# Two neighbouring heads' scores on the two row halves of TensorE, and weight units on three banks instead of four

**Profiler page.** How to read it: one execution, slowest core, us unless ns; L and a number is a source line. 1 busy time by engine, 2 the same in 40 slices (tenths; PEclk the granted TensorE clock), 3 DMA queues, 4 the chain that set the end, 5 groups by cost and what they waited for, 6 DMA issues and landing times.

```text
span 1231.7 us, 21210 instructions
## 1 busy us (share of the span) xinstructions
PE 1184.2 (96%) x8014; PEld 1086.2 (88%) x8014; DVE 743.3 (60%) x1080; ACT 588.4 (48%) x801; POOL 85.1 (7%) x119
## 2 busy tenths in 40 slices
PE   2999999999999999999989999999999999999997
PEld 1898899999898889899879888999999988999896
DVE  3776766685745465545458767668675544645554
ACT  4545444555454355444545544545554544544442
POOL 4000001320000000000010000023100000000000
PEclk9999999999999999999999999999999999999999
DMA  5652544647654456565627444256556353665561
GB/s 152 199 172 69 173 136 129 177 142 254 192 169 137 139 169 185 192 200 176 199 80 239 137 138 125 91 176 210 184 177 204 137 171 103 198 189 190 183 211 39
DMA packets 155443, 201.55 MB, mean 164 GB/s; under 512 B 6096, under 2 KB 110920, under 8 KB 155336
## 3 DMA queue, kind: packets, MB, share of 16 engines
q1 hardware_dynamic: 155208, 200.08, 50.7%
q0 software_dynamic: 128, 0.06, 0.3%
HBM read 199.04 MB, written 1.08 MB: 162 GB/s over the span
## 4 chain that ended last, share of the span: by engine, by line
PE 80%; issue 12%; POOL 4%; ACT 1%; DVE 1%; DMA 1%; SPq 0%; POOLq 0%; DVEq 0%; ACTq 0%
PE psum L1050 13%; PE psum L1051 13%; PE psum L1052 13%; PE psum L1059 10%; PE psum L1061 10%; PE psum L1060 10%; POOL s_sb L679 3%; PE psum L1123 2%; PE psum L1164 1%; PE psum L1136 1%; PE psum L1209 1%; PE psum L1186 1%; PE psum L1094 1%; POOL sms L702 1%; DMA raw<-in_w_in_dram 1%
## 5 line engine op out<-in xcount | busy, mean ns | idle before, releaser
L1353 DVE TENSOR_TENSOR w_lo<-raw,w_hi 128x2048 fp32r<-128x2048 f32 (+1 forms) x184 | 416.3, 2265 | 266.9 <-ACT w_hi L730 266.9
L730 ACT ACTIVATE w_hi<-raw 128x2048 fp32r<-128x2048 f32 (+2 forms) x188 | 349.1, 1858 | 150.9 <-PE psum L1061 127.6
L1050 PE MATMUL psum<-act_hi,w_hi 128*128 128x256 f32 x1344 | 385.3, 287 | 0.0
L1052 PE MATMUL psum<-act_hi,w_lo 128*128 128x256 f32 x1344 | 380.1, 283 | 0.0
L1051 PE MATMUL psum<-act_lo,w_hi 128*128 128x256 f32 x1344 | 380.1, 283 | 0.0
L1050 PEld LDWEIGHTS psum<-act_hi,w_hi 128*128 128x128 f32 x1344 | 257.6, 192 | 1.8 <-issue 0.5
L1051 PEld LDWEIGHTS psum<-act_lo,w_hi 128*128 128x128 f32 x1344 | 257.7, 192 | 1.1 <-issue 0.5
L1052 PEld LDWEIGHTS psum<-act_hi,w_lo 128*128 128x128 f32 x1344 | 257.5, 192 | 0.0
L1059 PE MATMUL psum<-w_hi,relu_hi 128*128 128x512 f32 x256 | 99.8, 390 | 0.0
L1060 PE MATMUL psum<-w_lo,relu_hi 128*128 128x512 f32 x256 | 99.8, 390 | 0.0
L1061 PE MATMUL psum<-w_hi,relu_lo 128*128 128x512 f32 x256 | 99.6, 389 | 0.0
(11 more groups left out here) (245 smaller groups left out, 1793.3 us busy)
## 6 DMA issues: line engine op xcount, KB each, us to landing
raw<-in_w_in_dram SPq DMA_DIRECT2D x36, 1024.0 KB, 5.3
raw<-in_w_up_dram SPq DMA_DIRECT2D x32, 1024.0 KB, 5.4
raw<-in_w_down_dram SPq DMA_DIRECT2D x32, 1024.0 KB, 5.1
raw<-in_w_gate_dram SPq DMA_DIRECT2D x24, 1024.0 KB, 6.8
raw<-in_w_ckv_dram SPq DMA_DIRECT2D x16, 1024.0 KB, 5.1
raw<-in_w_br_ssd_dram SPq DMA_DIRECT2D x8, 1024.0 KB, 8.4
raw<-in_w_mix_out_dram SPq DMA_DIRECT2D x8, 1024.0 KB, 5.4
raw<-in_w_cq_dram SPq DMA_DIRECT2D x8, 1024.0 KB, 5.2
```

What stands on the lines that cost most here:

```text
L730: ins = act.activation(w_hi[:, slot, cut], raw[:, slot, cut], ACT.Copy)
L1050: pe.matmul(dst, m_hi[:, k, cs], a_hi[:, k, :], start=k == 0, stop=False)
L1052: ins = pe.matmul(dst, m_lo[:, k, cs], a_hi[:, k, :], start=False, stop=k == kt - 1)
L1353: dve.tensor_tensor(w_lo[:, slot, 0:n], raw[:, slot, 0:n], w_hi[:, slot, 0:n].bitcast(F32), ALU.subtract).then_inc(lo_ready.sem, 1)
```

**Timings so far.**

| | before |
|---|---|
| time, median of 3 | 1234.22 us |
| profiled execution's span | 1231.7 us |
| TensorE busy (PE) | 1184.2 us, 96% |
| weight loads (PEld) | 1086.2 us |
| VectorE (DVE) | 743.3 us, 60% |
| ScalarE (ACT) | 588.4 us, 48% |
| GpSimd (POOL) | 85.1 us, 7% |
| chain that ended last | PE 80%, issue 12%, POOL 4% |
| score matmuls L1123 | 128, on the chain for 2% |

**Computes.**

```python
# mixer A: G = 4 query heads share one key head, head dimension 64
s = jnp.einsum('bnqkgd,bnskd->bnkgqs', qb, kb).astype(jnp.float32) * (hd ** -0.5)
s = jnp.where(mask[None, :, None, None], s, -jnp.inf)
m = jnp.maximum(jnp.max(s, axis=-1, keepdims=True), sink)
p = jnp.exp(s - m)
...
# mixer B: with 256 tokens, causal attention of 8 heads inside one block
s_own = jnp.einsum('bhqd,bhsd->bhqs', qs, k_own).astype(jnp.float32) * scale
...
merged = g_a * (y_a @ w_br_swa) + g_b * (y_b @ w_br_moba) + g_c * (y_c @ w_br_ssd)
x = x + merged @ w_mix_out
```

**Modification.**

`head_of` pairs heads 2j and 2j+1 instead of heads two apart. Both old heads of a job lay in the same 64 rows of two tiles of `qkT`; the new ones lie in the two row halves of one tile. Each head's scores go into a bank of their own, 4 (`SB_`) and 3 (`HB_`), instead of two halves of bank 4. The weight units rotate over banks 0 to 2. VectorE frees each head's bank by itself, and one settled step of a job is gone.

```diff
 def head_of(j, i):
-    return 4 * (j // 2) + j % 2 + 2 * i
+    return 2 * j + i
...
+UNIT_BANKS, HB_ = 3, 3
...
     if 0 <= job_at(s) < SSD_JOB0:
-        out.append((SB_, ("score", job_at(s))))
+        out += [(SB_, ("score", job_at(s), 0)), (HB_, ("score", job_at(s), 1))]
...
-                use(turn % 4, key)
+                use(turn % UNIT_BANKS, key)
...
             def job_scores(l, n):
                 branch, t, j = job_of(n)
-                key = ("score", n)
...
-                pe.wait_ge(*is_free(l, key))
+                for i in range(2):
+                    pe.wait_ge(*is_free(l, ("score", n, i)))
                 qk = (qkT_a, qkT_b)[branch]
-                half_p = slice((j % 2) * HD, (j % 2 + 1) * HD)
+                k_tile = 4 + (j // 2 if branch == 0 else j)
                 for i in range(2):
-                    q_tile = head_of(j, i) // 2
-                    k_tile = 4 + (j // 2 if branch == 0 else q_tile)
-                    ins = pe.matmul(bank(key)[:, i * 2 * P:i * 2 * P + (t + 1) * P],
-                                    qk[half_p, q_tile, t * P:(t + 1) * P], qk[half_p, k_tile, 0:(t + 1) * P],
-                                    start=True, stop=True)
-                ins.then_inc(full(key), 1)
+                    key = ("score", n, i)
+                    half_p = slice(i * HD, (i + 1) * HD)
+                    pe.matmul(bank(key)[:, 0:(t + 1) * P], qk[half_p, j, t * P:(t + 1) * P],
+                              qk[half_p, k_tile, 0:(t + 1) * P], start=True, stop=True).then_inc(full(key), 1)
...
                 for i in range(2):
-                    c = i * 2 * P
-                    ins = dve.tensor_tensor_reduce(s_sb[:, n % 2, c:c + keys], bank(key)[:, c:c + keys], mask, 1.0,
-                                                   -3.0e38, ALU.add, ALU.max, row_max[:, i:i + 1])
-                    if i == 0:
-                        steps.mark(ins)
-                ins.then_inc(free(key), 1)
-                steps.settle()
-                dve.wait_ge(*is_read(l, key))
+                    c, key = i * 2 * P, ("score", n, i)
+                    dve.tensor_tensor_reduce(s_sb[:, n % 2, c:c + keys], bank(key)[:, 0:keys], mask, 1.0,
+                                             -3.0e38, ALU.add, ALU.max, row_max[:, i:i + 1]).then_inc(free(key), 1)
+                for i in range(2):
+                    dve.wait_ge(*is_read(l, ("score", n, i)))
```

More of the change, by code:

```diff
@@ L276 @@
 BANK_OF, BANK_USES = make_banks()
-DVE_STEPS = 142
+DVE_STEPS = 126
 class Signal:
@@ L1567, in job_mask @@
                 branch, t, j = job_of(n)
-                key = ("score", n)
                 if n < SSD_JOB0:
-                    dve.wait_ge(*is_full(l, key))
+                    for i in range(2):
+                        dve.wait_ge(*is_full(l, ("score", n, i)))
                 else:
@@ L1591, in job_mask @@
                 for i in range(2):
-                    c = i * 2 * P
-                    ins = dve.tensor_tensor_reduce(s_sb[:, n % 2, c:c + keys], bank(key)[:, c:c + keys], mask, 1.0,
-                                                   -3.0e38, ALU.add, ALU.max, row_max[:, i:i + 1])
-                    if i == 0:
-                        steps.mark(ins)
-                ins.then_inc(free(key), 1)
-                steps.settle()
-                dve.wait_ge(*is_read(l, key))
+                    c, key = i * 2 * P, ("score", n, i)
+                    dve.tensor_tensor_reduce(s_sb[:, n % 2, c:c + keys], bank(key)[:, 0:keys], mask, 1.0,
+                                             -3.0e38, ALU.add, ALU.max, row_max[:, i:i + 1]).then_inc(free(key), 1)
+                for i in range(2):
+                    dve.wait_ge(*is_read(l, ("score", n, i)))
                 if branch == 0:
                     c = PC_SINK + head_of(j, 0)
-                    steps.link(dve.tensor_tensor(row_max[:], row_max[:], par[:, c:c + 3:2], ALU.max))
+                    steps.link(dve.tensor_tensor(row_max[:], row_max[:], par[:, c:c + 2], ALU.max))
                 h = HEADS * t + head_of(j, 0)
-                dve.tensor_scalar(neg_max[:, branch, h:h + 3:2], row_max[:], -ATT_SCALE, None, ALU.mult)\
+                dve.tensor_scalar(neg_max[:, branch, h:h + 2], row_max[:], -ATT_SCALE, None, ALU.mult)\
                    .then_inc(masked.sem, 1)
```

**Predicted.** The prediction took TensorE to bound the kernel, busy for 1184.2 of 1231.7 us. It summed 1234.2 + 18.2 (waits for banks) - 5.6 (score overlap) = 1246.8, predicted 1247 us, range 1240 to 1253.

**After the run.** Run time went up by 1.7%.

The change made the kernel slower: 1254.9 us (median of 4 runs, 1253.63 to 1257.54) against 1233.65 us for the kernel before, which has one run more here than in the table above. The ratio is 1.0174, with a 95% interval of 1.0162 to 1.0186.

The account below looks back on a forecast made before the run.

Parts of the forecast that it names:

- The direction and the main mechanism: Whole kernel: slower, chance 0.89; TensorE stands at stripes whose bank the stripe before filled, 18 us in two layers.
- the price of a stall: Second stripes on TensorE: each stands from its start to the end of the bank's read; nine us a layer.
- the overlap of the score matmuls: Score jobs: the middle two of four matmuls overlap, 0.23 us in 16 jobs, about 0.12 in 16; 5.6 us.
- Four waits: Second stripes: first branch 2.2 us, second branch 3.2, mixing 2.2, cross values 1.4; 18 us in two layers.
- Nothing later on TensorE has slack that gives it back: TensorE after the four waits: their 18 us in two layers stay in the kernel's time in full.
- Four stripes in each layer: Both branch projections, mixing, cross values: only their second stripes take a bank the stripe directly before filled; 18 us.
- one of those whose bank had been read long before: Weight units with turns counted by three: most find a bank read long before; no wait was priced for them.
- full overlap: Score jobs: if all passes overlapped in pairs, 11 us saved instead of 5.6.
- The strongest way to a faster kernel that the forecast named: Score jobs: full overlap also drops gaps of some 0.3 us, 20 us, ending at 1231 us; chance of faster 0.06.

**Why the prediction was wrong.**

The forecast was 1247 us with a range of 1240 to 1253; the kernel took 1254.9 us. The direction and the main mechanism were right, the size was 8 us short. The step that failed is the price of a stall: each was priced at its own length, and the half clock behind six of them, 9.4 us, was not in the sum. Besides, a fifth wait was missed and the overlap of the score matmuls sized too low.

- **The main cause.** TensorE is busy for 96% of the kernel before. With three banks in rotation five stripes in each layer (a stripe is the one to three weight units that add into the same banks) take a bank that was filled so shortly before that it is still to be read. TensorE stands at their start. With the rotation alone changed, and the scores as they were, the kernel took 1263.1 us, 29.6 us more than before, and had the same five waits. With the new scores, but four banks in every part of the layer in which no score is live, it took 1224.8 us, 30.1 us less than with the whole change. The new score matmuls are a gain; the rotation costs more than three times as much.
- **Four waits: right.** The forecast took each wait as the time from the start of the second stripe to the end of the read of the first, for the two branch projections, the mixing projection and the cross values: 2.2, 3.2, 2.2 and 1.4 us a layer. It put 18.2 us into the sum, though twice these four is 18.0. In the trace after they delay TensorE by 2.2, 3.1, 2.5 and 1.5 us in the first layer, 19.1 us in both. "Nothing later on TensorE has slack that gives it back" held too, but for 1 us.
- **"Four stripes in each layer": one was missed.** The forecast looked for stripes that take a bank from the stripe directly before. By that test the second stripe of the cross output projection is one too; the forecast left it out without a reason, and it did not wait, as it fills the taken bank 6 us after its start. The one that was missed is another. The key/value projection takes both banks of the query projection with only one unit between. Before the change it needed only the first of them again; now it also waits for the second, whose last reader, a short copy behind the rotary embedding of the second tile, ends at 47.93 us in the trace after, 0.6 us after TensorE had finished the unit ahead of the stripe. It was taken for one of those whose bank had been read long before. It cost 0.77 us of idle time and 1.0 us of delay a layer, 2.0 us in all.
- **The overlap of the row halves was sized too low.** The forecast let only the middle two of a job's four matmuls overlap: 0.23 us a job with 256 keys, 0.12 with 128 keys, 5.6 us in all, and named 11 us for full overlap. Measured were 0.42 and 0.22 us, which is two steps of four and so near the full overlap: in the trace after the first two of the four start together, and so do the last two. The strongest way to a faster kernel that the forecast named also had the gaps around a job go; they stayed, as 0.42 us is no more than the two steps. By the forecast's own numbers that way ends at 1232.4 us and not at the 1231 us that it gave. The two steps are 10.2 us over all jobs; some 1.6 of them came back as a longer wait for ScalarE's exponentials; 8.7 us stayed with four banks. This error hid part of the others.
- **A term was not in the sum: the clock.** The forecast priced a stall at its own length. Behind six of the ten stalls, those of 2.0, 3.1 and 2.3 us, TensorE was then granted half clock (1.2 GHz instead of 2.4) for a few microseconds, and the same matmuls fell 1.5 to 1.7 us further behind each time: 9.4 us. Without this term the sum below ends at 1245.1 us, inside the range. The trace before has a warning, shown under this list: the stall of 4.15 us between the layers has such a stretch of half clock behind it.

TensorE in the kernel before, at the end of the stall between the layers; the second row's columns are: window and its length, busy us (instructions) of PE, PEld, DVE, ACT and POOL, the granted clock, DMA share, GB/s.

```profile
628.93 0.79 PE L1059 MATMUL psum<-w_hi,act_hi 128*128 128x512 f32 x1 [4.15 <-DVE act_lo L1374]
...
630.00:632.00 2.00, 2.00 (x6) 1.60 (x5) 2.00 (x1) 0.90 (x1) 0.00 (x0) 0.50 0.30 102
```

Put together: 1246.8 forecast, +0.9 for the four waits, +2.0 for the fifth, +9.4 for the clock, -3.3 for the larger gain of the scores, and -1.3 for all the rest, mostly other waits that shrank, makes 1254.5. Measured were 1254.9. That the two are so close is in part luck: the terms come from one profiled run each, and the forecast started from 1234.2 us, while the kernel before has a median of 1233.65 us with its fourth run.

What stays open is why one stall lowers the clock and another of the same length does not. With four banks and only the longest stall, that of the second branch projection, put back (3.0 us idle), both layers had it, and with all three kernels that have this stall it was 6 of 6. For the two places with 2.0 to 2.3 us it was 8 of 8 in the two kernels with three banks throughout, but 1 of 4 where one such stall was put back alone in the kernel with four banks. A wait at the kernel's start had it in the two traces in which it lasted 2.01 and 2.03 us, and not in the six in which it lasted 1.01 to 1.78 us. The spread of the times decides nothing: 2.7 and 3.9 us with one of those stalls put back, but the kernel before, without any of them, spreads over 3.0 us in 18 runs and 4.2 us in 19. A dependence on where the stall falls in time, rather than on the program, would explain this; that is only argued.

**What to carry to other kernels.**

When a buffer is taken out of a rotation, write down for each user who had the buffer last, when that one's read ends, and when the new user first needs it. The distance in units alone does not tell: the key/value projection waited with one unit between, and the second cross output stripe did not with none, as it fills the taken bank only 6 us after its start. Where the new user waits for the buffer before that read ends, the busy engine pays the whole time between. And only the stages in which the buffer is really needed have to give it up: here the same idea with the bank lent only for 16 slots turned +21 us into -9 us. On a TensorE that is otherwise hardly idle, add to a stall of 2 us or more up to 1.7 us for the half clock behind it, an estimate from the ten stalls of the changed kernel. A matmul that uses half the rows is worth pairing with its neighbour on the other half: two pairs in sequence took 0.70 us where four singles took 1.13.

**What the runs showed that was not expected.**

With four banks and only the first branch stall put back, a stall of 2.01 us was followed by half clock in the first layer and by 1.00 in the second, in the same run. With only the mixing stall put back, a wait of 1.68 us at another place was followed by half clock, and the two stalls of 2.24 us were not. Waits that the kernel before has as well, of 1.0 to 1.4 us for the state-space mixer's scaling, had no such stretch behind them in its trace. Shortening a stretch of small work on TensorE by 0.42 us a job also did not shorten the chain everywhere: in three jobs a layer, instead of one, the turn of the attention weights had to wait for ScalarE's exponentials, and the wait that was there before grew from 0.42 to 0.64 us.
